# One place instead of two for the modulation rows that are streamed beside the in-projection

### What does this kernel compute?

```python
def first_block(x, c, w_mod, b_mod, ...):
    sc = jax.nn.silu(c)
    for layer in range(DEPTH):                       # DEPTH = 2
        mod = sc @ w_mod[layer] + b_mod[layer]       # w_mod: (2, 1024, 6144)
        shift1, scale1, gate1, shift2, scale2, gate2 = [m[:, None, :] for m in jnp.split(mod, 6, axis=-1)]
        h = rmsnorm(x, g_attn[layer]) * (1.0 + scale1) + shift1
        o = mixer_layer(h, w_in[layer], w_out[layer], ...)
        x = x + gate1 * o
        h = rmsnorm(x, g_mlp[layer]) * (1.0 + scale2) + shift2
        ...
        x = x + gate2 * ((jax.nn.silu(g) * u) @ w_down[layer])
    return rmsnorm(x, g_final)
```

### What does the change do?

The two places become one, in `v`. The two semaphores of the chunks become one that counts every chunk. A chunk's load now waits until the product before it has read the place, instead of the product before that. The program's order of loads and products is the same.

```diff
-        mod_w = [S[:, :, :], v[:, :, T:2 * T]]
+        mod_w = v[:, :, T:2 * T]
...
-            mod_rest0 mod_rest1
+            mod_rest
...
             def load_rest(l, q):
 
-                if q >= 2:
-                    sp.wait_ge(s["mod_used"], l * MOD_CHUNKS + (MOD_FIRST + q - 1))
-                sp.dma_start(mod_w[q % 2], mod_rows(l, 1 + q // KD, q % KD)).then_inc(s[f"mod_rest{q % 2}"], 16)
+                if q >= 1:
+                    sp.wait_ge(s["mod_used"], l * MOD_CHUNKS + (MOD_FIRST + q))
+                sp.dma_start(mod_w, mod_rows(l, 1 + q // KD, q % KD)).then_inc(s["mod_rest"], 16)
...
             def mod_rest(l, q):
 
-                pe.wait_ge(s[f"mod_rest{q % 2}"], l * (8 * MOD_REST) + 16 * (q // 2 + 1))
-                mod_products(bank[5 + 2 * (q // KD)], mod_w[q % 2], q % KD)
+                pe.wait_ge(s["mod_rest"], l * (16 * MOD_REST) + 16 * (q + 1))
+                mod_products(bank[5 + 2 * (q // KD)], mod_w, q % KD)
```

### Where does the old version spend its time?

One profiled execution on the slowest core, in us unless ns is written; L12 is line 12 of the kernel. 1 busy time (PEld: TensorE's weight loads), 2 busy tenths in 40 slices (PEclk: granted clock), 3 DMA queues, 4 the chain that ended last, 5 costly groups with the idle time before them and its releaser, 6 DMA issues.

```text
span 2510.9 us, 31819 instructions
## 1 busy us (share of the span) xinstructions
PE 2302.8 (92%) x11384; PEld 1579.6 (63%) x11384; DVE 1170.8 (47%) x2263; ACT 855.0 (34%) x1564; POOL 80.7 (3%) x84
## 2 busy tenths in 40 slices
PE   6999999999998999889999999989988799889886
PEld 3766567888886775668888867857865333333332
DVE  5345746534535347745435444864443422323335
ACT  3224733322323225633323244463333121212122
POOL 0000000000000000000000000000000111111110
PEclk8997899999999997999999999999999799999998
DMA  7761044323333640033233322203415599999996
GB/s 264 221 197 53 2 152 134 101 76 105 97 89 101 206 151 18 2 104 98 93 101 101 100 68 80 95 12 101 134 34 215 225 389 388 418 402 398 415 398 263
DMA packets 214549, 414.32 MB, mean 165 GB/s; under 512 B 20951, under 2 KB 177249, under 8 KB 197857
## 3 DMA queue, kind: packets, MB, share of 16 engines
q1 hardware_dynamic: 200833, 398.68, 44.7%
q0 software_dynamic: 11520, 8.43, 1.1%
q10 hardware_dynamic: 2016, 4.81, 0.5%
HBM read 420.24 MB, written 25.17 MB: 177 GB/s over the span
## 4 chain that ended last, share of the span: by engine, by line
PE 78%; DMA 8%; DVE 7%; issue 4%; ACT 3%; SPq 0%; ACTq 0%; DVEq 0%; PEldq 0%; POOLq 0%; PEld 0%
PE bank L729 10%; PE bank L731 9%; PE bank L730 9%; PE bank L657 7%; PE bank L659 6%; PE bank L658 6%; DMA arena<-in_expert_up_w 6%; PE bank L1101 5%; PE bank L1102 3%; PE bank L1110 3%; PE bank L776 2%; PE bank L750 2%; PE bank L637 2%; PE bank L613 2%; PE bank L766 2%
## 5 line engine op out<-in xcount | busy, mean ns | idle before, releaser
L657 PE MATMUL bank<-hT_r,arena_r 128*128 128x512 f32 x704 | 297.7, 423 | 21.3 <-DVE arena_r L1647 11.1
L1101 PE MATMUL bank<-arena,xT 128*64 128x512 f32 x560 | 265.9, 632 | 48.8 <-DMA arena<-in_expert_up_w 34.6
L659 PE MATMUL bank<-hT_r,arena_r 128*128 128x512 f32 x704 | 278.1, 395 | 0.0
L731 PE MATMUL bank<-hT_r,arena_r 128*128 128x512 f32 x704 | 275.5, 391 | 0.0
L1102 PE MATMUL bank<-arena,xT 128*64 128x512 f32 x560 | 266.3, 633 | 0.0
L658 PE MATMUL bank<-arena_r 128*128 128x512 f32 x656 | 259.3, 395 | 0.0
L730 PE MATMUL bank<-arena_r,S_r 128*128 128x512 f32 x528 | 207.3, 393 | 0.0
L2205 DVE TENSOR_TENSOR hT<-hT,bank 64x512 f32<-64x512 f32 x80 | 54.8, 685 | 321.8 <-PE bank L1089 295.5
L1101 PEld LDWEIGHTS bank<-arena,xT 128*64 128x64 f32 x560 | 79.2, 145 | 166.2 <-issue 150.9
L657 PEld LDWEIGHTS bank<-hT_r,arena_r 128*128 128x128 f32 x704 | 134.8, 192 | 76.1 <-issue 19.4
L659 PEld LDWEIGHTS bank<-hT_r,arena_r 128*128 128x128 f32 x704 | 134.3, 191 | 29.7
(11 more groups left out here) (428 smaller groups left out, 4385.5 us busy)
## 6 DMA issues: line engine op xcount, KB each, us to landing
arena<-in_expert_gate_w SPq DMA_DIRECT2D x32, 2048.0 KB
arena<-in_expert_up_w SPq DMA_DIRECT2D x32, 2048.0 KB
arena<-in_expert_down_w SPq DMA_DIRECT2D x32, 2048.0 KB, 14.1
arena<-in_w_up SPq DMA_DIRECT2D x88, 512.0 KB, 5.0
arena<-in_w_in SPq DMA_DIRECT2D x68, 512.0 KB, 6.1
arena<-in_w_mod SPq DMA_DIRECT2D x32, 1024.0 KB, 6.7
arena<-in_w_down SPq DMA_DIRECT2D x40, 512.0 KB, 4.0
S<-in_w_mod SPq DMA_DIRECT2D x16, 1024.0 KB, 5.0
```

The costliest lines, as they stand in the source:

```text
L657: mm(b[:, :], w_h, hT_r[:, k, :], start=start, stop=False)
L659: return mm(b[:, :], w_l, hT_r[:, k, :], start=False, stop=stop)
L731: return mm(b[:, :], w_slot(arena_r, i, piece)[:, at:at + P], hi, start=False, stop=stop)
L1101: mm(bank[half][gate0:gate0 + SUB, :], x, expert_weights(slot, 0)[:, k, :], start=k == 0, stop=k == KD - 1)
```

### How fast was the old version?

| | |
|---|---|
| time, median of 3 runs | 2513.39 us (2510.89 to 2514.07) |
| the profiled execution's own time | 2512.78 us |
| its span in the profile | 2510.9 us |
| mean granted TensorE clock | 0.955 of full speed |
| TensorE matmul busy | 2302.8 us (92% of the span) |
| TensorE weight load busy | 1579.6 us (63%) |
| VectorE busy | 1170.8 us (47%) |
| ScalarE busy | 855.0 us (34%) |
| TensorE's share of the chain that ended last | 78% |
| DMA's share of that chain | 8% |

### What did the forecast say?

The prediction took TensorE to bound the stage, its products following without a gap. Waits of 4.5 + 6.0 + 1.3 = 11.8 us on top of 2513.5 us gave 2525 us, between 2516 and 2532 us.

### What happened to the run time?

Run time went up by 0.62%.

The kernel after takes 2528.98 us (median of 4 runs, 2527.08 to 2529.89) against 2513.64 us before (median of 4, 2510.89 to 2514.07): ratio 1.0062, 95% interval 1.0045 to 1.008, or 15.3 us slower.

The account below looks back on a forecast made before the run.

Parts of the forecast that it names:

- The last load of a layer misses its product, and TensorE waits 4.5 and 6.0 us for it: Late in-projection: the last modulation load, landing after 9.9 and 11.4 us, exceeds 5.41 us left; TensorE waits 4.5 and 6.0 us.
- It is late because of the weight load ahead of it, which reads 128 columns at a time: DMA queue: line 439's two transfers delay each layer's last modulation load to 9.9 and 11.4 us, against usual 4.8 to 5.1.
- The weight load slips by one product and still stands directly ahead of the last load: DMA queue: line 439's load also moves one product later, so the same landings of the load behind it meet 5.41 us.
- Other loads may miss by some tenths, 1.3 us together: In-projection: several other modulation loads following an ordinary weight load may land some tenths late, estimated at 1.3 us for all.
- Sum 11.8 us: Whole kernel: predicted slowdown of 4.5 + 6.0 + 1.3 = 11.8 us, from the two layers' last-load waits and small misses.
- Unused score buffers give nothing back: Score buffers: nothing waited for them, so leaving them unused saves no time.

### Why was the prediction right, and what it left out?

The main cause of the 15.3 us is one load in each of the two layers: the sixteenth and last chunk of the modulation matrix. It stands in the DMA queue directly behind the one weight load of line 439, whose two transfers read rows of 512 bytes, and lands 16.0 us after that weight load was issued in layer 0 and 16.4 us after it in layer 1. With one place instead of two both are issued one product later, 6.67 us here, and TensorE, which had no wait there before, starts its last product 4.55 us late in layer 0 and 5.07 us late in layer 1. During the wait its granted clock falls from 1.00 to 0.50 (2.4 to 1.2 GHz), and the work behind it takes 2.6 us longer in each layer.

- *The last load of a layer misses its product, and TensorE waits 4.5 and 6.0 us for it.* Right in layer 0, and 1.0 us too long in layer 1: the waits were 4.5 and 5.0 us. The prediction laid the old landing of each layer against the 5.41 us that one place leaves from a load's issue to its product: in layer 0 the load again landed after 9.9 us, in layer 1 after 10.4 instead of 11.4.
- *It is late because of the weight load ahead of it, which reads 128 columns at a time.* Shown for this load. With its rows doubled in width (one half tile then gets other weights) and the order of loads and waits as in the slow kernel, the last chunk landed after 5.1 us, TensorE didn't wait, and the time was 2512.6 us against 2513.0 before. That 512-byte rows are slow everywhere is not so: in the kernel before, the MLP's up matrix, loaded in equal transfers and also right behind a modulation load, landed after 6.1 and 7.3 us, where this weight load took 7.4 and 12.7. Why it is so much slower stays open.
- *The weight load slips by one product and still stands directly ahead of the last load.* Shown, and this slip is what costs, not the last chunk's own missing place. With the second place given back to the last chunk alone, that chunk was issued 4.2 us earlier and still landed 16.1 us after the weight load's issue; the time stayed at 2527.8 us. With two places for the last two chunks, which lets the weight load go out one product earlier again, it was 2514.7 us. The Trainium skill, page "DMA: Bandwidth & Descriptors", section "Queues, rings and completion order", says that each DMA engine consumes its descriptors in ring order; the unmoved landing agrees with that.
- *Other loads may miss by some tenths, 1.3 us together.* Slightly too much: the spacings give 0.24 and 0.59 us, 0.8 us together. The weight loads of the other slots slipped as well and made ScalarE wait 23.1 us instead of 1.1 in the first layer's in-projection, but this was off the path.
- *Sum 11.8 us.* The sum lacked a term: the clock, 5.1 us in the two layers. The terms for layer 1 and for the small misses were too large by 1.4 us together, which hid part of it, and that is luck. The profiled executions give 4.55 + 5.07 for the waits, 2.58 + 2.56 for the slow stretch behind them and 0.8 for the small misses, 15.6 us; the medians differ by 15.3. (The two profiled executions differ by 17.2 us. At the end of layer 1's in-projection the slower one is 15.0 us behind; the rest arises later and isn't explained. It is less than the spread of the runs, 2.8 us in the kernel after.) That the slow stretch comes from the idle time was shown by filling the wait with 19 matmuls whose result nobody reads: the granted clock stayed at 1.00 where it had been 0.50, and product and half tile took 6.59 us instead of 9.16; the whole kernel took 2525.2 us. The Trainium skill, page "TensorE: Matmul & The Clock Gate", section "Part 1: The HAM clock gate (the "warmup" mystery)", puts it as "the default state is throttled, and activity releases the throttle"; these two traces agree.
- *Unused score buffers give nothing back.* Nothing in the trace after contradicts this; no wait on them stood in the way before.

### What carries over to other kernels?

Before a second place is taken away, look up the longest landing of the loads that use it, load by load, and what stands ahead of each in the queue; the median of 5.1 us hid the two that mattered, 9.9 and 11.4 us. A load that waits in an in-order queue also delays every load behind it, so the place that counts can be another load's: here the slip of the weight load in front did the harm. Price a wait of TensorE of several microseconds with the slow stretch that follows it, here 2.6 us on top of 4.6 to 5.1 us.

### What did the runs show of the hardware that was not expected?

- One load in rows of 512 bytes can be much slower than in rows twice as wide: 1 MB of the in-projection's weights in two transfers landed after 7.6 and 12.6 us in the one form and 6.0 and 6.9 us in the other, with a modulation load of 1 MB ahead of both.
- Rows of 512 bytes alone don't do this. The MLP's up matrix in rows of that size moved 285 GB/s over 12 us with the DMA engines busy throughout, while 84 GB/s moved as the slow weight load drained. The modulation rows of 2 KB moved 403 GB/s (182 to 183 us, kernel after). The Trainium skill, page "DMA: Bandwidth & Descriptors", section "Specifications", gives 512 bytes and more as the least transfer for line rate. At just that size these traces show less than with wider rows, and the measurement decides.
- Issuing a load isn't always short. With the last chunk issued right behind the weight load of short rows, its issue on SyncE took 4.54 us in layer 0 and 4.92 in layer 1, where the usual issue of a modulation load takes 0.34 to 0.37 us.
